# Hybrid encoder trunk on eight cores: mixer A's key copies moved ahead, an output projection's tiles reordered, two ScalarE steps moved ahead, and the odd layer's values computed first, for all heads at once

## The chip, the cores and the metric

The kernel runs on all 8 cores of one Trainium2 chip. A core has TensorE (PE in the profile; its weight loads are PEld), VectorE (DVE), ScalarE (ACT), GpSimd (POOL) and SyncE (SP), which here does little but issue transfers on DMA queue q1. The metric is the device time of the slowest core, in microseconds (us). Before the change it is 464.52 us, the median of 3 runs (464.02 to 464.58).

## The reference

The input is a sequence of 512 tokens of width 1024, seen as a grid of 8 rows by 64 columns. There are two layers, each a mixer and a feed-forward part, with a residual around each, and a final norm; everything is float32. Cut to what matters:

```python
h = x
# layer 0 (even): mixers A and B side by side, one output projection
z = rmsnorm(h, g_ev) @ w_in
o_a = mla_attention(...)        # 8 heads, keys and values from a rank-128 row
o_b = dilated_attention(...)    # 8 heads, three dilations
h = h + concat([o_a, o_b]) @ w_out
h = h + (silu(n0 @ w_gate) * (n0 @ w_up)) @ w_down      # n0 = rmsnorm(h), D_FF = 2816
# layer 1 (odd): mixer C
qkv = rmsnorm(h, g_od) @ w_qkv                          # 1024 -> 3 * 16 heads * 64
o_c = neighbourhood_attention(q, k, v, rpb)             # all 8 rows x 16 columns, clamped
h = h + o_c @ w_out_c
h = h + (silu(n1 @ w_gate1) * (n1 @ w_up1)) @ w_down1
return rmsnorm(h, g_fin)
```

## The kernel before

**Cores.** Each core owns 64 tokens (8 columns by 8 rows, `NQ`). Until the odd layer's keys and values it works on its window of 184 tokens (`W`: its columns and the 15 around them, by 8 rows), since mixer C needs those neighbours; after mixer C it works on its 64 tokens alone. Cores exchange nothing, so each streams all weights through itself.

**Chunks and slots.** Weights come from memory as chunks of 512 KB (256 KB in the first phases) in a fixed order, `CHUNKS`, through one DMA queue. `SLOTS` is the list of TensorE's steps, one chunk a slot: the phases of mixers A and B (`ckv` ... `A`, `B`), `eo` (output projection of layer 0, 8 chunks), `u0` (gate and up, 44), `d0` (down, 22), `c` (mixer C's keys, queries and values, one chunk each for each of 8 pairs of heads: 24), `oo` (its output projection, 8), `u1` (44) and `d1` (22). Every engine runs through the same slots in a loop of its own; `tile_at(s, lag)` and `pair_at(s, lag)` say which attention tile or pair of heads a step behind by `lag` slots is for, and within a slot the order of the calls is the engine's order.

**Precision.** Where a product must be more exact than one pass, a weight chunk is split in two: ScalarE copies the rounded high part (`copy` in `split(c)`, L892, tiles `w_hi` or `wf_hi`) and VectorE subtracts it for the low part (L1171, `w_lo`, `wf_lo`). The activations have a high and a low part too. With windows of 184 tokens, `pair_product` (L513) takes both parts of the activations as one operand of 368 columns:

```python
mm(halves(dst[:, 0:2 * n], n), lhs[0], pair, start=first, stop=False, skip_group_check=True)
return mm(dst[:, 0:n], lhs[1], pair[:, 0, :], start=False, stop=final, skip_group_check=True)
```

so the weights are the stationary operand and the result has features as rows; the second half of the bank (activation's low part times the high weights) is copied out by ScalarE and added by VectorE. `product` (L505) makes the same three terms as three matmuls (L509, L510, L511 are its lines) with any operand stationary. `own_product` (L671, L672) serves `oo`, `u1` and `d1` from the raw chunks without a split.

**Mixer A and B.** A tile is one block of scores: TensorE scores (L569), ScalarE exponentials (L918), POOL the division (L1525), TensorE turns (L577), ScalarE the copy `pt` (L892), TensorE the outputs (L596). `keys_a(i)` are ScalarE's two copies of mixer A's keys out of the banks that the next A or B chunk needs; they stand in the second half of ScalarE's slot, after `turned`, the output copy and `split`. TensorE's chunk of kind B that follows (L747) waits for them. `swapped` (tile `sw`) is the copy for the rotary part, which POOL works on next.

**Mixer C.** For each pair of heads, three chunks: keys (8 pairs of matmuls as above), queries (8 small matmuls, L796, for the own 64 tokens) and values (as the keys). The values come out with features as rows and must be turned: `v_low` copy, `values_c` on VectorE (L1333, L1335), `values_c` on TensorE (transposes, L619), `values_c` on ScalarE. The norm's root of layer 1 (`root(rms_b...)`, a Sqrt, whose table is loaded first) and VectorE's reciprocal follow after slot ("c", 1), since every key, query and value is multiplied by it.

**Places for the weights.** Chunks lie in regions of the local memory: `NEAR` (5 places), `EARLY` (12), `MIDDLE` (4), `TOP` (2), and three that other data hold at first and that open later: `LATE` (9 places) at the end of `d0`, `RING` (8) when mixer C's chunks are used, `LAST` (3) near it:

```python
OPENS = {NEAR: -1, EARLY: AT["eo", 7] + 2, LATE: AT["d0", FT - 1] + 2, RING1: AT["c", 23] + 1, RING2: AT["c", 23] + 1,
         LAST: AT["c", 21] + 10, MIDDLE: AT["d0", 0] + 3, TOP: -1}
```

SyncE issues the loads in the order of the chunks, so a load that waits for its region holds all that follow. `LATE` also waits for the odd layer's sum of squares, which it must not overwrite.

Of the kernel before, what the change touches and what calls it, by code (L numbers as in the profile page):

```python
# [26 lines left out]
P = 128  # L27
# [36 lines left out]
def _slots():  # L64
# [5 lines left out]
    s += [("c", i) for i in range(24)] + [("oo", i) for i in range(7)] + [None, ("oo", 7)]  # L70
# [49 lines left out]
OPENS = {NEAR: -1, EARLY: AT["eo", 7] + 2, LATE: AT["d0", FT - 1] + 2, RING1: AT["c", 23] + 1, RING2: AT["c", 23] + 1,  # L120
         LAST: AT["c", 21] + 10, MIDDLE: AT["d0", 0] + 3, TOP: -1}
# [3 lines left out]
def freed(c):  # L125

    if c in WIDE_NO:
        return SLOT_OF[c] - 1
    return SLOT_OF[c] + 1


def _places():
# [4 lines left out]
    for c in range(U0, len(CHUNKS)):  # L137
        first = min(range(len(free)), key=lambda k: free[k])
# [33 lines left out]

LANDINGS = []
# [5 lines left out]

def _split_slot(c):  # L180
# [4 lines left out]
    before, n = raw_before(c), WIDE_NO[c]  # L185
    after = 0 if before is None else SLOT_OF[before] + 2
# [11 lines left out]

X_PARTS = [(0, 1), (1, 2), (2, 4), (4, 6), (6, 8)]
# [6 lines left out]
SUM_AT = {n: i + 1 for i, n in enumerate(["ev", "col", "kv", "q", "f0", "od", "f1"])}  # L206


def build(nc, xT, gains, consts, tabK, tabA, tabB, tabBq, lnc, cmask, bias, fin_rows, streams, out):
    ctx = ExitStack()  # L210
    with ctx:
# [66 lines left out]
        with attention:  # L278
# [21 lines left out]
        xo = o[:].rearrange("p k w -> p (k w)")[:, S:2 * S].rearrange("p (k n) -> p k n", n=NQ)  # L300
        second_ring = ExitStack()
# [15 lines left out]
        with late:  # L317
# [11 lines left out]
        K_BANK, V_BANK, SC_C, TURN_C, Q_BANK = 0, 2, 4, 5, 6  # L329
        OWN, LAST_NORM, DOWN = (1, 2), 3, 6  # L330
# [9 lines left out]
        chunk_used, ss_done, score_done, pt_done, pv_done, vt_done, eo_done, turned_done, hidden_turned, q_turned = [sem(n) for n in (  # L340
            "chunk_used ss_done score_done pt_done pv_done vt_done eo_done turned_done hidden_turned q_turned").split()]

        w_hi_ready, xn_hi_done, sq_act, root_done, csq_done, cn_hi_done, kpe_low, kpe_act, vA_done, vB_act, kA_done, swap_done, \
            exp_done, pt_act, o_act, xb_act, sqb_done, gate_low_done, silu_done, up_low_done, h_high, k_low_done, q_rows_done, v_low_done, vC_done, ptC_done, oP_act, half_act, y_squared, fin_act, \
            own_silu_done = [sem(n) for n in (
                "w_hi_ready xn_hi_done sq_act root_done csq_done cn_hi_done kpe_low kpe_act vA_done vB_act kA_done swap_done "
                "exp_done pt_act o_act xb_act sqb_done gate_low_done silu_done up_low_done h_high k_low_done q_rows_done v_low_done vC_done ptC_done oP_act half_act y_squared fin_act "
# [1389 lines left out]
```

## Time and profile before

| | us |
|---|---|
| median of 3 runs | 464.52 |
| lowest, highest | 464.02, 464.58 |
| the profiled execution's own time | 463.85 |
| its longest span (core 7) | 461.8 |
| the other cores' spans | 459.1 to 461.7 |
| PE busy on core 7 | 433.8 (94%) |
| DVE, ACT busy | 268.8 (58%), 227.6 (49%) |
| q1's share of the 16 DMA engines | 70.8% |

The profile is of one execution. A span is from a core's first to its last instruction; 2.05 us of the profiled execution lie outside core 7's. The granted TensorE clock is 1.000 on core 7 and at least 0.993 on every core. All times within the program below are from the start of core 7's span.

### The profile page before, as it was taken

To read this page: it belongs to the slowest core of one execution; us is meant where nothing else is said; L and a number is where in the kernel's file an instruction comes from. 1 tells how busy PE (TensorE), PEld (TensorE's weight loads), DVE (VectorE), ACT (ScalarE), POOL (GpSimd) and SP (SyncE) were. 2 spreads that over 40 slices of the span, in tenths; PEclk is the share of its full clock that TensorE was granted. 3 is DMA by queue.
4 is the path that set the end of the run, shared out by engine and by line. 5 is a ranking of instruction groups with operands and counts; after the bars stand their busy time and mean duration, and the time that the engine had idled before them with its cause. 6 is when DMAs were issued, how large, how long until landed. Compare 5 with 4: busy or idle time off the path is not lost.

```text
span 461.5 us, 7348 instructions; the slowest of 8 cores (459.1 to 461.8 us)
## 1 busy us (share of the span) xinstructions
PE 434.8 (94%) x2754; PEld 348.5 (76%) x2754; DVE 268.8 (58%) x447; ACT 227.7 (49%) x406; POOL 60.9 (13%) x66
## 2 busy tenths in 40 slices
PE   2899999998989989999999999999899999899995
PEld 1688877766668979999999999999789994333531
DVE  1978556666544274799988885666657662312101
ACT  3744465756363365667667663555555642401201
POOL 2110413352334000140000000001100000000000
PEclk9999999999999999999999999999999999999999
DMA  8983233110153759999998779977699999999992
GB/s 215 314 275 108 69 97 97 46 46 1 45 152 125 227 193 307 318 354 318 322 366 262 240 224 287 320 222 225 173 309 333 342 320 267 330 341 342 304 335 69
DMA packets 33602, 106.61 MB, mean 231 GB/s; under 512 B 3936, under 2 KB 5728, under 8 KB 33568
## 3 DMA queue, kind: packets, MB, share of 16 engines
q1 hardware_dynamic: 32672, 104.72, 71.6%
q10 hardware_dynamic: 896, 1.44, 1.0%
q8 instruction: 22, 0.36, 0.3%
q14 instruction: 12, 0.10, 0.1%
HBM read 105.88 MB, written 0.26 MB: 230 GB/s over the span
## 4 chain that ended last, share of the span: by engine, by line
PE 83%; ACT 5%; DVE 4%; issue 3%; DMA 2%; POOL 1%; SPq 0%; ACTq 0%; DVEq 0%
PE ps L516 24%; PE ps L671 13%; PE ps L517 10%; PE ps L509 4%; PE ps L510 4%; PE ps L511 4%; PE ps L757 4%; PE ps L577 2%; PE ps L596 2%; PE ps L796 2%; DMA x_all<-in_xT 2%; PE ps L569 2%; ACT w_hi L892 1%; ACT sw L892 1%; PE ps L672 1%
## 5 line engine op out<-in xcount | busy, mean ns | idle before, releaser
L516 PE MATMUL ps<-xb,w_hi 128*128 128x368 f32 x240 | 70.6, 362 | 1.9 <-DVE w_lo L1171 0.9
L516 PE MATMUL ps<-xb,wf_hi 128*128 128x368 f32 x240 | 70.2, 361 | 0.8 <-DVE xb L1275 0.5
L517 PE MATMUL ps<-xb,w_lo 128*128 128x184 f32 x240 | 59.5, 248 | 0.0
L517 PE MATMUL ps<-xb,wf_lo 128*128 128x184 f32 x240 | 59.2, 247 | 0.0
L1171 DVE TENSOR_TENSOR w_lo<-w_raw,w_hi 128x512 fp32r<-128x512 f32 (+2 forms) x36 | 34.5, 962 | 22.6 <-ACT w_hi L892 22.5
L516 PEld LDWEIGHTS ps<-xb,w_hi 128*128 128x128 f32 x240 | 45.2, 188 | 3.0 <-DVE w_lo L1171 1.9
L516 PEld LDWEIGHTS ps<-xb,wf_hi 128*128 128x128 f32 x240 | 45.1, 188 | 1.4 <-DVE xb L1275 0.7
L517 PEld LDWEIGHTS ps<-xb,w_lo 128*128 128x128 f32 x240 | 45.9, 191 | 0.0
L517 PEld LDWEIGHTS ps<-xb,wf_lo 128*128 128x128 f32 x240 | 45.9, 191 | 0.0
L892 ACT ACTIVATE w_hi<-w_raw 128x512 fp32r<-128x512 f32 (+2 forms) x36 | 26.5, 743 | 12.6 <-PE ps L517 6.0
L1171 DVE TENSOR_TENSOR w_lo<-w_early,w_hi 128x1024 fp32r<-128x1024 f32 x21 | 26.4, 1260 | 7.6 <-ACT w_hi L892 7.6
L1525 POOL TENSOR_TENSOR p<-p,small 128x512 f32<-128x512 f32 x24 | 25.7, 1079 | 33.7 <-DVE small L1196 33.7
L1171 DVE TENSOR_TENSOR wf_lo<-w_early,wf_hi 128x1024 fp32r<-128x1024 f32 x22 | 27.4, 1255 | 4.5 <-ACT wf_hi L892 4.5
L509 PE MATMUL ps<-xn_hi,w_hi 128*128 128x512 f32 x40 | 19.7, 492 | 10.1 <-DVE xn_lo L1370 9.9
L516 PE MATMUL ps<-h,w_hi 128*128 128x368 f32 x96 | 27.6, 359 | 0.3 <-DVE w_lo L1171 0.3
L892 ACT ACTIVATE wf_hi<-w_early 128x1024 fp32r<-128x1024 f32 x22 | 22.9, 1051 | 2.7 <-PE ps L517 2.4
L517 PE MATMUL ps<-h,w_lo 128*128 128x184 f32 x96 | 23.8, 248 | 0.0
L892 ACT ACTIVATE w_hi<-w_early 128x1024 fp32r<-128x1024 f32 x21 | 22.0, 1053 | 2.7 <-PE ps L517 2.2
L516 PE MATMUL ps<-h,wf_hi 128*128 128x368 f32 x80 | 22.9, 358 | 0.2 <-DVE wf_lo L1171 0.2
L757 PEld LDWEIGHTS ps<-o,w_raw 128*128 128x128 f32 x128 | 20.1, 190 | 3.9 <-issue 3.9
L757 PE MATMUL ps<-o,w_raw 128*128 128x184 f32 x128 | 21.4, 320 | 1.3 <-issue 0.7
L509 PEld LDWEIGHTS ps<-xn_hi,w_hi 128*128 128x128 f32 x40 | 8.3, 208 | 16.6 <-issue 12.3
(275 smaller groups left out, 993.9 us busy)
## 6 DMA issues: line engine op xcount, KB each, us to landing
w_early<-in_w_u SPq DMA_DIRECT2D x36, 512.0 KB, 15.0
w_early<-in_w_d SPq DMA_DIRECT2D x24, 512.0 KB, 12.2
w_raw<-in_w_u SPq DMA_DIRECT2D x19, 512.0 KB, 10.9
w_early<-in_w_c SPq DMA_DIRECT2D x12, 512.0 KB, 7.1
w_raw<-in_w_d SPq DMA_DIRECT2D x11, 512.0 KB, 9.8
w_late<-in_w_u SPq DMA_DIRECT2D x10, 512.0 KB, 17.2
w_raw<-in_w_B SPq DMA_DIRECT2D x16, 256.0 KB, 2.9
w_raw<-in_w_eo SPq DMA_DIRECT2D x8, 512.0 KB, 4.8
```

Source lines behind the costliest of these rows:

```text
L509: mm(dst, lhs[0], rhs[0], start=first, stop=False, **kw)
L510: mm(dst, lhs[0], rhs[1], start=False, stop=False, **kw)
L511: return mm(dst, lhs[1], rhs[0], start=False, stop=final, **kw)
L516: mm(halves(dst[:, 0:2 * n], n), lhs[0], pair, start=first, stop=False, skip_group_check=True)
L517: return mm(dst[:, 0:n], lhs[1], pair[:, 0, :], start=False, stop=final, skip_group_check=True)
L569: last = mm(dst, qB[:, buf, Q_LO[r]:Q_LO[r] + P], kB[:, buf, :], start=True, stop=True)
L577: last = nc.tensor.transpose(ps[:, PTB + t % 2, k * P:(k + 1) * P], p[:, t % 4, k * P:(k + 1) * P], ident)
L671: mm(ps[0:NQ, bank, 0:n], lhs, w[:, 0:n], start=first, stop=final)
L757: last = mm(ps[:, m // 2, (m % 2) * W:(m % 2 + 1) * W], raw_tile(c, j), o[:, k, :], start=(k == 0 and m % 2 == 0), stop=(k == 7), skip_gro ...
L892: return nc.scalar.activation(out, in_, ACT.Copy, scale=scale)
L1171: return tt(out, full, high.bitcast(F32), sub)
L1525: tt(pu, pu, rden[:, t:t + 1].to_broadcast([P, n]), mul).then_inc(norm_done, 1)
```

## The change

It has five parts.

1. **Mixer A's keys.** `keys_a` moves from the second half of ScalarE's slot to its head, behind the exponentials and ahead of `turned`, the output copy and `split`.
2. **`eo`'s tiles.** In the first chunk, the two tiles of bank 1 (m = 2, 3) come last, and only they wait for `swap_done` 8, the others for 7. The last two tiles of chunk 6 are done with chunk 7, behind the last outputs.
3. **"Third high part".** `split(U0 + 2)` is called right behind `split(U0 + 1)`.
4. **Root's table.** Behind the slot of ("eo", 7) ScalarE takes a square root of one column, so that the Sqrt table is loaded before `split` and before layer 0's feed-forward root.
5. **Odd layer.** `SLOTS` has 8 value chunks `cv` first, then 16 chunks `c` (for each pair of heads queries, then keys). Value chunk k takes, for all 16 heads, the k-th 128 rows of the weights (a strided view of eight loaded chunks, so all eight must have landed before the first split, and their places, `EARLY` 0 to 7, come free with the last one's split). The activations are stationary and the weights move, 512 columns at a time; tokens are the rows, so nothing is turned. The low parts of the activations lie in another order of tokens (own 64 last first), so that the last 64 of the high part and the first 64 of the low part stand side by side as one operand of 128 columns: one matmul makes both. `norm_column` fetches the root per token; ScalarE and VectorE scale the values out in six operations. The pair loop has 2 slots a pair instead of 3; `v_low`, `values_c` on three engines and their buffers go. The regions' openings follow: `RING` after `c` 15. `oo`'s empty slot stands one chunk earlier.

The core of the diff:

```diff
-    s += [("c", i) for i in range(24)] + [("oo", i) for i in range(7)] + [None, ("oo", 7)]
+    s += [("cv", k) for k in range(KT)] + [("c", i) for i in range(16)]
+    s += [("oo", i) for i in range(6)] + [None, ("oo", 6), ("oo", 7)]
...
-OPENS = {NEAR: -1, EARLY: AT["eo", 7] + 2, LATE: AT["d0", FT - 1] + 2, RING1: AT["c", 23] + 1, RING2: AT["c", 23] + 1,
-         LAST: AT["c", 21] + 10, MIDDLE: AT["d0", 0] + 3, TOP: -1}
+OPENS = {NEAR: -1, EARLY: AT["eo", 7] + 2, LATE: AT["d0", FT - 1] + 2, RING1: AT["c", 15] + 1, RING2: AT["c", 15] + 1,
+         LAST: AT["c", 14] + 10, MIDDLE: AT["d0", 0] + 3, TOP: -1}
...
+LOADS = list(range(len(CHUNKS)))
+_cv, _kq = CHUNK["cv", 0], CHUNK["c", 0]
+LOADS[_cv:_kq + 5] = [*range(_kq, _kq + 5), *range(_cv, _kq)]
...
+EO_ORDER = [list(range(8 * i, 8 * i + 8)) for i in range(8)]
+EO_ORDER[0] = [0, 1, 4, 5, 6, 7, 2, 3]
+EO_ORDER[7] = EO_ORDER[6][6:] + EO_ORDER[7]
+EO_ORDER[6] = EO_ORDER[6][:6]
...
                     if i == 0:
-                        pe.wait_ge(swap_done, 8)
-                    for j in range(8):
-                        k, m = EO_TILES[8 * i + j]
+                        pe.wait_ge(swap_done, 7)
+                    for n in EO_ORDER[i]:
+                        k, m = EO_TILES[n]
+                        if i == 0 and m == 2:
+                            pe.wait_ge(swap_done, 8)
...
+                elif phase == "cv":
+                    pe.wait_ge(xb_low, KT + i + 1)
+                    hi, lo = parts(c)
+                    for g in range(2):
+                        w = slice(g * S, (g + 1) * S)
+                        product(ps[0:V1, V_BANK + g, :], (xb[:, i, 0, 0:V1], xb[:, i, 1, NQ:W]), (hi[:, w], lo[:, w]), i == 0, i == KT - 1)
+                        both = xb[:, i, :, :].rearrange("p z n -> p (z n)")[:, V1:W + NQ]
+                        mm(ps[:, V_BANK + 2 + g, :], both, hi[:, w], start=(i == 0), stop=False)
+                        last = mm(ps[:, V_BANK + 2 + g, :], both, lo[:, w], start=False, stop=(i == KT - 1))
...
                 t = tile_at(s, 1)
                 if t is not None:
                     exps(t)
+                if past(s)[0] == "A":
+                    keys_a(past(s)[1])
                 t = tile_at(s, 3)
                 if t is not None and t % 3 != 1:
                     turned(t)
...
+                if past(s) == ("eo", 7):
+                    nc.scalar.activation(row_scale, gain[:, EPS_COL:EPS_COL + 1], ACT.Sqrt)
                 for c in SPLIT_AT.get(s, ()):
-                    split(c)
+                    if c != U0 + 2:
+                        split(c)
+                    if c == U0 + 1:
+                        split(c + 1)
...
-                if phase == "A":
-                    keys_a(i)
...
+                if past(s) == ("cv", 7):
+                    act.wait_ge(chunk_used, after_chunk("cv", 7))
+                    act.wait_ge(odcol_done, 1)
+                    copy(vC[0:V1, 0, :], ps[0:V1, V_BANK, :], rcol_c[0:V1, 0:1]).then_inc(vC_act, 1)
+                    for m in (2, 3):
+                        copy(vC[HD:P, m, :], ps[HD:P, V_BANK + m, :], rcol_c[HD:P, 1:2]).then_inc(vC_act, 1)
```

**The order on ScalarE around the last mixer A chunk.** `kA` are `keys_a`'s copies, `pt` the turned exponentials, `w_hi` a split's high part, `sw` the rotary copy. Before:

```order
L918 ACTIVATE p,small<-ps,small 128x512
L892 ACTIVATE pt<-ps 128x4x128
L892 ACTIVATE w_hi<-w_raw 128x512
L892 ACTIVATE kA<-ps 64x512 x2
L892 ACTIVATE sw<-ps 32x512 x4
```

and after, at the same place:

```order
L973 ACTIVATE p,small<-ps,small 128x512
L946 ACTIVATE kA<-ps 64x512 x2
L946 ACTIVATE pt<-ps 128x4x128
L946 ACTIVATE w_hi<-w_raw 128x512
L946 ACTIVATE sw<-ps 32x512 x4
```

The two key copies pass one `pt` copy and one split.

**The order on ScalarE where `eo` ends and `u0` begins.** `sq_b` and `xb` are the residual's squares and high parts, `rms_b` the root, `by_low` the gate's low half. Before:

```order
L951 ACTIVATE sq_b<-x_res 128x368
L892 ACTIVATE w_hi<-w_raw 128x1024
L908 ACT_TABLE_LOAD
L908 ACTIVATE rms_b<-ps,gain 128x184
L892 ACTIVATE by_low<-ps 128x368
```

and after:

```order
L1006 ACTIVATE sq_b<-x_res 128x368
L1112 ACT_TABLE_LOAD
L1112 ACTIVATE small<-gain 128x1
L946 ACTIVATE w_hi<-w_raw 128x1024
L963 ACTIVATE rms_b<-ps,gain 128x184
L946 ACTIVATE by_low<-ps 128x368
```

The table load passes the split; the third high part stands where it stood.

**The order on TensorE in mixer C**, between two chunks of keys or values in the steady part (`pC`, after it `bt`: exponentials to be turned; `kC`: scores; L796, L849: a queries chunk; `vT`: values to be turned; `ptC`: outputs; `q_rows`, after it `o`: queries to be turned). Before, between the keys and the values of a pair:

```order
L517 MATMUL ps<-xb,wf_lo 128x184
L626 MATMUL ps<-cst,pC 92x128 x2
L610 MATMUL ps<-kC,qC 128x184
L796 MATMUL ps<-w_early,o 64x128 x8
L619 MATMUL ps<-cst,vT 92x128 x2
L516 MATMUL ps<-xb,wf_hi 128x368
```

and between that and the next chunk of the kind:

```order
L516 MATMUL ps<-xb,wf_hi 128x368
L517 MATMUL ps<-xb,wf_lo 128x184
L639 MATMUL ps<-ptC,vC 64x64 x4
L604 MATMUL ps<-cst,q_rows 128x64
L516 MATMUL ps<-xb,w_hi 128x368
```

and after, between one pair's keys and the next pair's:

```order
L644 MATMUL ps<-cst,o 128x64
L650 MATMUL ps<-kC,o 128x184
L849 MATMUL ps<-w_top,o 64x128 x8
L680 MATMUL ps<-ptC,vC 64x64 x4
L664 MATMUL ps<-cst,bt 120x128
L665 MATMUL ps<-cst,bt 64x128
L552 MATMUL ps<-xb,w_hi 128x368
L553 MATMUL ps<-xb,w_lo 128x184
```

A pair now has one chunk of 8 times two matmuls (L552, L553) instead of two, and no transposes of values (L619).

## Rows read from the trace of the kernel before

**Rows 1.** The page's part 1: busy us (share of the span) and instructions.

```profile
PE 433.8 (94%) x2754; PEld 347.5 (75%) x2754; DVE 268.8 (58%) x447; ACT 227.6 (49%) x406; POOL 60.8 (13%) x66
```

**Rows 2.** Timeline around mixer A's last chunk: ACT, then PE (start, length, engine, [idle before]).

```profile
108.22 0.60 ACT L892 ACTIVATE pt<-ps 128x512 f32<-128x512 f32 x1 [2.42 <-PE ps L577]
...
109.24 1.18 ACT L892 ACTIVATE kA<-ps 64x512 f32<-64x512 f32 x2
...
110.52 1.49 PE L747 MATMUL ps<-xq,w_raw 128*128 128x184 f32 x8 [1.47 <-issue]
...
115.24 0.66 PE L577 MATMUL ps<-cst,p 128*128 128x128 f32 x4 [0.69 <-POOL p L1525]
```

**Rows 3.** Timeline where `eo` begins: PE, then ACT.

```profile
137.53 2.73 PE L757 MATMUL ps<-o,w_raw 128*128 128x184 f32 x16 [0.73 <-issue]
140.55 1.47 PE L596 MATMUL ps<-pt,vA 128*64 128x184 f32 x16 [0.29 <-issue]
...
139.88 0.58 ACT L892 ACTIVATE pt<-ps 128x512 f32<-128x512 f32 x1
```

**Rows 4.** Timeline where `eo` ends: PE, then DVE.

```profile
165.89 2.73 PE L757 MATMUL ps<-o,w_raw 128*128 128x184 f32 x16 [0.61 <-DVE o L1385]
...
165.40 0.35 DVE L1385 COPY o<-ps 64x184 f32<-64x184 f32 x1
```

**Rows 5.** Timeline of the feed-forward root of layer 0: ACT, DVE, PE.

```profile
177.83 1.06 ACT L892 ACTIVATE w_hi<-w_raw 128x1024 fp32r<-128x1024 f32 x1 [4.94 <-PE ps L517]
178.91 1.28 ACT L908 ACT_TABLE_LOAD   x1
...
178.92 1.23 DVE L1171 TENSOR_TENSOR w_lo<-w_raw,w_hi 128x1024 fp32r<-128x1024 f32 x1 [5.99 <-ACT w_hi L892]
180.65 1.30 DVE L1180 RECIPROCAL rms_b<-rms_b 128x184 f32<-128x184 f32 x1 [0.51 <-ACT rms_b L908]
...
184.29 0.44 PE L516 MATMUL ps<-xb,w_hi 128*128 128x368 f32 x1 [0.88 <-DVE w_lo L1171]
```

**Rows 6.** TensorE's timeline: two steps of a three-term product, and one pair of mixer C.

```profile
117.30 0.40 PE L509 MATMUL ps<-xn_hi,w_hi 128*128 128x512 f32 x1
...
118.00 0.40 PE L509 MATMUL ps<-xn_hi,w_hi 128*128 128x512 f32 x1
...
364.06 0.51 PE L610 MATMUL ps<-kC,qC 128*128 128x184 f32 x2
...
365.52 0.42 PE L619 MATMUL ps<-cst,vT 128*92 128x128 f32 x2
...
368.09 0.45 PE L639 MATMUL ps<-ptC,vC 92*64 92x64 f32 x8
...
371.24 0.51 PE L610 MATMUL ps<-kC,qC 128*128 128x184 f32 x2
```

**Rows 7.** Stretches of core 7: start:end and length; busy of PE, PEld, DVE, ACT, POOL; clock, DMA share, GB/s.

```profile
323.90:392.40 68.50, 65.95 (x550) 54.78 (x548) 39.61 (x100) 34.39 (x84) 5.32 (x10) 1.00 0.87 289
382.00:386.00 4.00, 4.00 (x28) 1.88 (x26) 1.82 (x8) 1.62 (x6) 0.00 (x0) 1.00 0.45 146
```

**Rows 8.** The queue of weights: issues of `w_late` and `w_ring`, and q1 over 334 to 382.

```profile
328.99 5.04 SPq L481 DMA_DIRECT2D w_late<-in_w_oo  x8
...
L481 SPq DMA_DIRECT2D w_ring<-in_w_u x8: 328/494/1539, 382.5 to 387.1; - x8
...
DMA to landing us min/median/max: 5.0/9.5/13.4
...
q1 hardware_dynamic: 4321, 15.73, 98.1%
```

**Rows 9.** The last chunks of weights, `w_raw` over 430 to 462.

```profile
L671 PE MATMUL ps<-w_raw,hP x10: 592/592/592, 450.2 to 455.8; 128*64 128x512 f32 x10
...
L481 SPq DMA_DIRECT2D w_raw<-in_w_d x3: 1145/1692/1699, 431.4 to 434.3; - x3
...
DMA to landing us min/median/max: 19.0/19.1/19.5
```

More of the change, by code:

```diff
@@ L137, in _places @@
     for c in range(U0, len(CHUNKS)):
-        first = min(range(len(free)), key=lambda k: free[k])
+        if CHUNKS[c][0] == "cv":
+            first = [(region, n) for _, region, n in free].index((EARLY, CHUNKS[c][1]))
+        else:
+            first = min(range(len(free)), key=lambda k: free[k])
         _, region, n = free[first]
@@ L487, in _ @@
                 sp.dma_start(x_all[:, a:b, :], xT[:, a:b, :]).then_inc(x_landed[n], 16)
-            for c in range(3, len(CHUNKS)):
+            for c in LOADS[3:]:
                 load(c)
@@ L635, in outputs_c @@
                     pe.wait_ge(oP_dve, q)
-                for k in range(2):
+                else:
+                    pe.wait_ge(vC_act, 3)
+                    pe.wait_ge(vC_dve, 3)
+                g, r = divmod(q, 4)
+                for plane, rows, a in ((g, slice(0, V1), 0), (2 + g, slice(0, HD), P)):
                     for hd in range(2):
-                        c = slice(k * P + hd * HD, k * P + (hd + 1) * HD)
-                        last = mm(ps[hd * HD:(hd + 1) * HD, OB, hd * HD:(hd + 1) * HD], vC[0:KC, q % 2, c], ptC[0:KC, q % 2, c],
-                                  start=(k == 0), stop=(k == 1))
+                        h = slice(hd * HD, (hd + 1) * HD)
+                        last = mm(ps[h, OB, h], vC[rows, plane, r * P + hd * HD:r * P + (hd + 1) * HD],
+                                  ptC[rows, q % 2, a + hd * HD:a + (hd + 1) * HD], start=(a == 0), stop=(a == P))
                 last.then_inc(pv_done, 1)
@@ L894, in split @@
             def split(c):
-                act.wait_ge(landed[raw_place(c)[0]], LANDINGS[c])
+                for e in range(c, CV_LAST + 1) if CHUNKS[c] == ("cv", 0) else (c,):
+                    act.wait_ge(landed[raw_place(e)[0]], LANDINGS[e])
                 if parts_free(c):
@@ L1274, in residual_low @@
                     dve.wait_ge(xb_act, KT * n + m + 1)
-                    stt(out=dst[:, 1, :], in0=x[:, m, :], scalar=gain[:, g:g + 1], in1=dst[:, 0, :].bitcast(F32), op0=mul, op1=sub
-                        ).then_inc(xb_low, 1)
+                    for a, b, to in ((0, V1, NQ), (V1, W, 0)) if n else ((0, W, 0),):
+                        last = stt(out=dst[:, 1, to:to + b - a], in0=x[:, m, a:b], scalar=gain[:, g:g + 1],
+                                   in1=dst[:, 0, a:b].bitcast(F32), op0=mul, op1=sub)
+                    last.then_inc(xb_low, 1)
             def gate(q):
@@ L1312, in keys_c @@
                 k = kC[:, q % 2, :]
-                tt(k, ps[:, K_BANK + q % 2, 0:W], k_low[:], add).then_inc(k_sum, 1)
+                tt(k, ps[:, K_BANK[q % 2], 0:W], k_low[:], add).then_inc(k_sum, 1)
                 dve.wait_ge(k_sum, q + 1)
```

222 lines of the change are left out of this document (112 added, 110 removed).

## The prediction

> **What bounds the kernel now.** I read the page's first part, then TensorE's timeline for its gaps, then stretches of the odd layer, then the queue of weights. TensorE is busy 94% [rows 1], so time comes back where it has a gap ahead of it or less to do, and only if nothing else holds the end. The gaps that the change touches are few: 1.47 and 0.69 us near mixer A's last chunk [rows 2], 0.73 and 0.29 at the head of `eo` [rows 3], 0.61 near its end [rows 4], 0.88 at the first root of the feed-forward part [rows 5], and 2.55 us spread over mixer C with `oo`, which last from 323.9 to 392.4 with 65.95 busy [rows 7].
>
> The second thing to see is the queue of weights. Once `LATE` opens at 328.99, q1 moves 15.73 MB in 48 us at 98.1% of the DMA engines [rows 8]: 328 GB/s, 1.60 us for a chunk of 0.524 MB. TensorE eats `u1` and `d1` faster than that; it lives on the stock of chunks. At 382.5 the ring's eight loads are issued, late: the first needs 5.0 us to land [rows 8], and from 382 to 386 the share is 0.45 at 146 GB/s [rows 7]. From 387.5 (382.5 + 5.0) the 42 last chunks land one per 1.61 us: the last is issued at 434.3 and lands 19.0 to 19.1 later, 453.4 [rows 9], and (453.4 - 387.5) / 41 = 1.61. The last chunk's first matmul is at about 455.3, one half chunk ahead of the last one at 455.8 [rows 9]. So the whole queue is only 1.9 us ahead of TensorE at the end. This number decides what the odd layer's part is worth.
>
> **The change, part by part.** *Keys of mixer A.* Before mixer A's last chunk's follower, L747 stands still for 1.47 us until 110.52. ScalarE was idle 2.42 us until 108.22 and then did the turned copy, a split and only then `kA`, 109.24 to 110.42 [rows 2]. Called first, `kA` falls into that idle time, and the gap closes. The split and `sw` behind it come 1.18 us earlier. But 4.7 us later TensorE waits 0.69 us for POOL's division, which stands behind POOL's step on `sw` [rows 2]; that chain moves with `sw`, so its end comes 1.18 earlier, and TensorE, which reaches it 1.47 earlier, waits for it again. I give the place 1.2. For the other three A chunks I found a small gap only at one and take 0.2. Sum 1.4; bounds 0.7 (the turned copy and outputs now wait for `kA`) and 2.2 (both gaps gone).
>
> *First chunk of `eo`.* It starts 0.73 us late, for `swap_done` 8. With only 7 asked it starts earlier, but the outputs behind its 16 matmuls already wait 0.29 us for `pt`, copied 139.88 to 140.46 [rows 3], and nothing moves that copy. What is gained at the head is waited for there: 0, between 0 and 0.7. *Last tiles of chunk 6 behind the outputs:* the wait of 0.61 us is for VectorE's copy at 165.40 [rows 4], which queues behind a low part of 1.22 us (such a part is L1171 in rows 5) and not for the outputs alone. 0, between 0 and 0.6. *Third high part:* the order of both engines is as before; 0 by construction.
>
> *Root's table.* The load of 1.28 us stands at 178.91 between the split and the root [rows 5]. In its new place it falls into the 4.94 us of idle ahead of 177.83. Then the root could be 1.28 earlier, but VectorE's reciprocal also waits for the low part of 178.92 + 1.23 = 180.15, instead of 180.65, and it must still do the reciprocal, two products and the next low part ahead of TensorE's 184.29. So 0.5 of the 0.88 us returns; the high part of that chunk comes 1.28 earlier and adds nothing. I take 0.55, between 0 and 0.9.
>
> *Odd layer on TensorE.* Added: 8 chunks of values with 2 x 5 matmuls of 512 columns, 80. Three such steps start 0.70 us from one to the next, 117.30 to 118.00, 0.233 each [rows 6]: 18.7 us. Removed, per pair of heads: the transposes and the one chunk of values (or keys, they are alike), from 365.52 to 368.09, 2.57 us [rows 6]: 8 x 2.57 = 20.6. Net 1.9 less. A pair takes 371.24 - 364.06 = 7.18 us now [rows 6] and would take 4.6. The idle 2.55 us [rows 7] lie at the first pairs, where scores wait for keys that wait for root, reciprocal and splits. After the change all of that happens behind 18.7 us of value chunks that need neither. I let it go entirely: 1.9 + 2.5 = 4.4 us for TensorE alone. Against it, ScalarE and VectorE have a cycle per pair: keys' copy, split (1.06), low part (1.23) [rows 5], queries, keys, minima, exponentials, turned copies. I add it up to 4.8 to 4.95 from rows like these, over the 4.6: up to 8 x 0.3 = 2.4 us of waits for TensorE. They matter only if TensorE still sets the end.
>
> *Odd layer in the queue.* `LATE` still opens behind a sum of squares: two value chunks are 4.7 us, against a keys and a queries chunk with the sum, 5.1, now; with the sum behind them about 0.5 later. One of mixer C's chunks has moved behind that opening: `EARLY` 0 to 7 are held until the last value split, so one chunk more, 75 instead of 74: 1.6 us. `RING` opens after 16 chunks that end some 15 us earlier than the queue gets there, so the hole at 382 to 386 closes: 4 x (1 - 146/328) = 2.2. Last landing: 453.4 + 0.5 + 1.6 - 2.2 = 453.3. TensorE, 4.4 us ahead, would want the last chunk at 450.9, gets it at 453.3 and starts it then, instead of at 455.3: 2.0, and with about 0.1 from landing to first matmul the odd layer gives 1.9. The queue opens relative to `d0`'s end, so the 1.95 of the first parts adds to it whole.
>
> The sum: 1.4 + 0 + 0.55 + 1.9 = 3.85. The profiled execution took 463.85; 460.0 after. The median of the runs stands 0.67 above that execution: 460.7.
>
> One rule would put the end elsewhere. The row shows 328 GB/s on core 7 at a share of 98.1% [rows 8]. The Trainium skill ("HBM Reference", "Specifications (TRN2)") says that with both cores of a pair streaming, each gets about 358 GB/s; by that, an estimate, a chunk would take 1.46 us and TensorE would keep the end, as in rival 1. The trace does not agree with that figure, and the sum goes by the row.
>
> **The rivals.** *1. TensorE keeps the end.* If 74 intervals in a row, without the hole, run at 1.57 or less, the last landing is 2.2 us or more earlier and TensorE's 4.4 count. For it: fewer splits at once on the memory in mixer C, and part of the 1.61 may be the issues' own waiting for places. Against: two long stretches agree on 1.60 and 1.61 [rows 8, 9]. Then 1.95 + 4.4 = 6.35, 457.5 own, 458.2 median; with some waits of the ScalarE and VectorE cycle, 459.
>
> *2. The early gains don't arrive and the cycle in mixer C costs.* Each early gap has a second waiter right behind it [rows 2, 3, 5]. With half of 1.95 lost, and 1 us of the odd layer's, the gain is 2: 462.5. For it: three of four places show the second wait at 0.29 to 0.69 us. Against: rows 2 show ScalarE idle for 2.42 us.
>
> *3. Slower: the queue is the bound, and its rate is a little worse.* It now carries one chunk more with no slack at its end. Every 0.01 us per chunk costs 0.74 us; the whole gain of 3.85 is gone at 1.60 + 3.85/74 = 1.652, 317 GB/s. At 1.68, 312 GB/s, 5.9 us are lost against 3.85 gained: 466.6. For it: the stretch 323.9 to 392.4 as a whole shows 289 GB/s at a share of 0.87 [rows 7], 332 when filled up to 1.00, so nothing in rows 7 to 9 is that slow; other loads at the same time could be. Against: the same kinds of chunks go through the same queue, at 1.61 to the very end.
>
> *4. It does nothing:* the first two orders show that the steps moved, and mixer C's order that a chunk per pair is gone; only the third high part does nothing, and it is costed so.
>
> **How the numbers follow.** Forecast (the queue sets the end, early parts pay): 0.50, own range 459.4 to 462.0 from the early parts' bounds and 1.59 to 1.62 a chunk. Rival 1: 0.22, 457.5 to 459.4. Rival 2: 0.18, 462.0 to 464.5. Rival 3: 0.08. The rest, 0.02, is even further down. About 0.2%, 0.9 us, is what a measurement of this kernel can tell from no change. Leaving out half of rival 3 and the outer parts of rival 1 and 2 gives 457.8 to 463.6. Faster by over 0.2% (below 463.6): 0.50 + 0.02 + 0.22 + 0.12 = 0.86; within it 0.08 (0.06 of rival 2, 0.02 of rival 3); slower 0.06.
>
> **What the profile after would show.** Right: no gap of over 0.5 us at L747's follower near 110; `eo` starts earlier and its outputs wait about 1 us; a table load ahead of the split near 177, and a wait of about 0.3 where 0.88 was; 80 value matmuls in 18.7 us; pairs every 4.6 to 4.95 us; no dip of q1 where the ring's loads are; TensorE waits for DMA at the last two to five chunks of `d1`, 2 us in all; last landing about 451.3 (453.3 less 1.95) from the span's start. Wrong: no such waits and a last landing well ahead of its use (rival 1); q1 below 317 GB/s with the waits for DMA growing to 4 us and more (rival 3); long waits for `k_low` or `kC` in the pairs that reach the end. The prediction is most at risk in the rate per chunk and in what is left of TensorE's lead after the pair cycle.

## The result, and the profile after

The changed kernel takes 460.88 us (median of 6 runs, 460.26 to 461.21) against 464.55 for the kernel before (6 runs): ratio 0.9922, 95% interval 0.9905 to 0.9939, so 3.6 us faster. 460.7 was forecast. Run again beside later kernels it took 461.04, ratio 0.9930 (0.9905 to 0.9954). A few executions (one of `k12_after`, 509.94 us, and one of `k4_odd`, 496.83, among them) had the cores of one die at a lower granted clock, and no time or ratio given here counts them. The profiled execution took 460.52; its cores' spans are 456.2 to 458.7. Where a core stands in that list changes with each execution: the first `cq` matmul starts anywhere from 21.3 to 24.6 us after a core's first instruction. So I compare stretches, each from one matmul to another of the same core; they agree between cores and executions within about 0.1 us where no clock and no slow low part (last section) disturbs them.

| stretch, us (median of 8 cores) | before | after | forecast |
|---|---|---|---|
| first matmul of `cq` (L710, after: L751) to first of `u0` | 145.71 | 144.55 | 144.3 |
| first matmul of `u0` to `d0` | 103.6 to 104.6 | 103.1 to 104.2 | 0.55 less |
| last matmul of `d0` to first of `oo` | 59.33 | 55.64 | |
| first to last matmul of `oo` | 8.79 | 10.36 | |
| last matmul of `d0` to first of `u1` | 71.07 | 68.97 | 66.7 |
| `d1`, first to last matmul | 20.24 | 20.23 to 21.53 | 22.6 |

The expectation of `k1_keys` below calls the start of the first stretch "first L747"; its 145.7 us count from `cq`'s first matmul. From the first L747 (and its like after) they are 99.77 and 98.62, the same difference.

The page's first part, of core 5, answers to [rows 1]: the share is the same; this core's span is 458.7.

```profile
PE 432.7 (94%) x2696; PEld 345.2 (75%) x2696; DVE 268.0 (58%) x444; ACT 225.9 (49%) x410; POOL 60.5 (13%) x66
```

Timeline of core 5 around mixer A's last two chunks (PE; ACT; PE), against [rows 2]:

```profile
92.99 0.38 PE L632 MATMUL ps<-pt,vA 128*64 128x184 f32 x2 [0.71 <-issue]
...
106.42 1.20 ACT L946 ACTIVATE kA<-ps 64x512 f32<-64x512 f32 x2 [0.44 <-PE ps L547]
108.40 0.60 ACT L946 ACTIVATE pt<-ps 128x512 f32<-128x512 f32 x1 [0.79 <-PE ps L613]
...
114.33 0.33 PE L613 MATMUL ps<-cst,p 128*128 128x128 f32 x1 [1.32 <-POOL p L1574]
```

`kA` now lies in ScalarE's idle time and L747's gap of 1.47 us is gone. Two waits took its place: 0.71 us at the A chunk before, where the outputs wait for a turned copy that comes later (the run `k1_keys` shows why), and 1.32 instead of 0.69 at the turns.

Timeline of core 5 at the head and the end of `eo` (PE), against [rows 3, 4]:

```profile
135.71 2.66 PE L800 MATMUL ps<-o,w_raw 128*128 128x184 f32 x16
139.62 1.47 PE L632 MATMUL ps<-pt,vA 128*64 128x184 f32 x16 [1.25 <-issue]
...
164.96 2.73 PE L800 MATMUL ps<-o,w_raw 128*128 128x184 f32 x16 [0.41 <-DVE o L1428]
167.94 0.41 PE L552 MATMUL ps<-xb,w_hi 128*128 128x368 f32 x1 [0.26 <-DVE xb L1328]
```

The head's wait of 0.73 became 0.96 more at the outputs. At the end, the wait for VectorE's copy is shorter by 0.20, and that for the first residual parts, right behind, fell from 0.87 (in the trace before) to 0.26; `k2_eo` shows that only the second is a gain.

The root (ACT; PE), core 5, against [rows 5]:

```profile
171.35 1.28 ACT L1112 ACT_TABLE_LOAD   x1
...
177.44 0.42 ACT L963 ACTIVATE rms_b<-ps,gain 128x184 f32<-128x184 f32 x1
...
182.15 0.44 PE L552 MATMUL ps<-xb,w_hi 128*128 128x368 f32 x1 [0.29 <-DVE w_lo L1223]
```

The table load is out of the way and 0.88 is 0.29, as forecast.

The odd layer on core 7 as a stretch (columns as in [rows 7]), from `d0`'s end until shortly before `u1`:

```profile
320.42:388.94 68.52, 66.41 (x496) 52.27 (x494) 38.27 (x94) 32.81 (x88) 5.40 (x10) 1.00 0.89 289
```

One pair of heads of mixer C on core 7, against [rows 6]. `bt` are the exponentials, `ptC` the turned copies, `cm` the keys' low part, the first `o` VectorE's queries, `kC` keys and, on PE, scores. ACT and DVE in order, then PE:

```profile
360.91 0.45 ACT L1034 ACTIVATE bt<-bt,small 128x184 f32<-128x184 f32 x1 [2.54 <-DVE small L1386]
361.36 0.41 ACT L946 ACTIVATE ptC<-ps 120x128 f32<-120x128 f32 x2
361.67 0.36 ACT L946 ACTIVATE cm<-ps 128x64 f32<-128x64 f32 x2
362.03 1.06 ACT L946 ACTIVATE w_hi<-w_raw 128x1024 fp32r<-128x1024 f32 x1
363.12 1.23 DVE L1223 TENSOR_TENSOR w_lo<-w_raw,w_hi 128x1024 fp32r<-128x1024 f32 x1 [1.21 <-ACT w_hi L946]
364.38 0.46 DVE L1379 TENSOR_TENSOR o<-ps,rms_q 64x64 f32<-64x64 f32 x2
364.86 0.35 DVE L1367 TENSOR_TENSOR kC<-ps,cm 128x184 f32<-128x184 f32 x1
365.52 0.34 DVE L1386 CUSTOM_DVE_ANT_0 bt<-ps,bt 128x184 f32<-128x184 f32 x1
365.90 0.45 ACT L1034 ACTIVATE bt<-bt,small 128x184 f32<-128x184 f32 x1 [2.65 <-DVE small L1386]
...
361.02 0.55 PE L650 MATMUL ps<-kC,o 128*128 128x184 f32 x2
366.01 0.55 PE L650 MATMUL ps<-kC,o 128*128 128x184 f32 x2 [0.26 <-DVE small L1386]
370.99 0.55 PE L650 MATMUL ps<-kC,o 128*128 128x184 f32 x2 [0.25 <-DVE small L1386]
```

This is a loop of ScalarE and VectorE: exponentials, copies, split, low part, queries, keys, minima, and the next exponentials, which waited 2.65 us for the minima. Once round is 365.90 - 360.91 = 4.99 us, and TensorE's scores come every 4.99 and 4.98. TensorE waits for the loop, though only 0.25 of it is shown as idle; more of it lies in the matmul ahead of the scores (L644), which starts 0.61 us before them here and 0.19 in `k11_split_first`. The loop sets only the later pairs: from one pair's scores to the next's it is 4.06, 4.45, 4.76, 4.99, 4.98 and 4.56 us.

The end on core 2, the core that waited longest (PE, then SP's last issue):

```profile
449.15 0.64 PE L712 MATMUL ps<-w_raw,hP 128*64 128x512 f32 x1
...
450.80 0.64 PE L712 MATMUL ps<-w_top,hP 128*64 128x512 f32 x1 [0.58 <-DMA w_top<-in_w_d]
...
452.04 0.64 PE L712 MATMUL ps<-w_late,hP 128*64 128x512 f32 x1 [0.16 <-DMA w_late<-in_w_d]
...
432.67 1.29 SPq L517 DMA_DIRECT2D w_late<-in_w_d  x1
```

The last load lands at 452.00, 0.04 ahead of its use. From `oo`'s first chunk (335.00) the 73 that follow come every 1.60 us, on core 7 (332.80 to 449.45) too. Cores 1, 2, 5 and 6 take their last chunk within 0.05 us of its landing and have lost 0.05 to 1.3 us to such waits; on cores 0, 3, 4 and 7 it had landed 0.3 to 1.1 us before. In the profiled execution of `k12_after`, the same kernel, `d1` takes 20.23 to 20.31 us on seven cores and 20.58 on one: there such waits cost 0.35 us at most. The hole at the ring's loads is gone: on core 7 each stretch of 8 us from 334 to 446 has a DMA share of 0.96 or more.

### The profile page after: what moved, and what is told of

It is laid out like the page before. It is cut to its first block, busy times and chain, and to the rows that moved or that the text cites. A ratio compares the mean times of both kernels' runs of the same rounds, so it can differ in the third digit from the quotient of the medians.

```text
span 458.7 us, 7206 instructions; the slowest of 8 cores (456.2 to 458.7 us)
## 1 busy us (share of the span) xinstructions
PE 432.7 (94%) x2696; PEld 345.2 (75%) x2696; DVE 268.0 (58%) x444; ACT 225.9 (49%) x410; POOL 60.5 (13%) x66
## 4 chain that ended last, share of the span: by engine, by line
PE 75%; DVE 6%; ACT 6%; DMA 6%; issue 5%; POOL 1%; ACTq 1%; SPq 0%; DVEq 0%
PE ps L552 19%; PE ps L712 10%; PE ps L553 8%; PE ps L545 5%; PE ps L546 5%; PE ps L547 5%; DMA w_late<-in_w_d 4%; PE ps L800 4%; PE ps L613 2%; PE ps L632 2%; ACT w_hi L946 2%; PE ps L605 2%; DMA x_all<-in_xT 2%; ACT sw L946 1%; PE ps L713 1%
## 5 line engine op out<-in xcount | busy, mean ns | idle before, releaser
L552 PE MATMUL ps<-xb,wf_hi 128*128 128x368 f32 x208 | 60.7, 360 | 1.2 <-DVE wf_lo L1223 0.7
L552 PE MATMUL ps<-xb,w_hi 128*128 128x368 f32 x208 | 61.0, 361 | 0.7 <-DVE w_lo L1223 0.3
L553 PE MATMUL ps<-xb,w_lo 128*128 128x184 f32 x208 | 51.5, 248 | 0.0
L553 PE MATMUL ps<-xb,wf_lo 128*128 128x184 f32 x208 | 51.4, 247 | 0.0
L552 PEld LDWEIGHTS ps<-xb,wf_hi 128*128 128x128 f32 x208 | 39.1, 188 | 2.1 <-DVE wf_lo L1223 1.7
L552 PEld LDWEIGHTS ps<-xb,w_hi 128*128 128x128 f32 x208 | 39.1, 188 | 1.8 <-DVE w_lo L1223 1.1
L553 PEld LDWEIGHTS ps<-xb,wf_lo 128*128 128x128 f32 x208 | 39.8, 191 | 0.0
L553 PEld LDWEIGHTS ps<-xb,w_lo 128*128 128x128 f32 x208 | 39.8, 191 | 0.0
L1223 DVE TENSOR_TENSOR w_lo<-w_early,w_hi 128x1024 fp32r<-128x1024 f32 x24 | 30.0, 1255 | 9.8 <-ACT w_hi L946 9.8
L552 PE MATMUL ps<-h,w_hi 128*128 128x368 f32 x96 | 27.6, 358 | 0.3 <-DVE w_lo L1223 0.3
L553 PE MATMUL ps<-h,w_lo 128*128 128x184 f32 x96 | 23.8, 248 | 0.0
L552 PE MATMUL ps<-h,wf_hi 128*128 128x368 f32 x80 | 22.9, 358 | 0.2 <-DVE wf_lo L1223 0.2
L1548 DVE SCALAR_TENSOR_TENSOR own_hid<-ps,small,own_silu 64x512 f32<-64x512 f32 (+1 forms) x6 | 4.2, 708 | 28.1 <-ACT own_silu L1199 28.1
## 6 DMA issues: line engine op xcount, KB each, us to landing
w_late<-in_w_u SPq DMA_DIRECT2D x9, 512.0 KB, 18.9
```

The source lines that it names most:

```text
L1223: return tt(out, full, high.bitcast(F32), sub)
```

## The experiments

**Each early part alone, and the odd layer alone.** Four kernels, run against the kernel before.

`k1_keys`: the kernel before with

```diff
+                if past(s)[0] == "A":
+                    keys_a(past(s)[1])
                 t = tile_at(s, 3)
...
-                if phase == "A":
-                    keys_a(i)
```

> The kernel before with the keys of mixer A copied first, and nothing else. Measured inside the trace, from TensorE's first matmul of mixer A's and B's raw chunks (first L747) to the first matmul of u0: 145.7 us before. Theory 1 (the forecast): the gap of 1.47 us goes and only part of it comes back, 1.4 us less, 144.3. Theory 2 (the waits are displaced: turned copies and POOL's division come later or stay, and TensorE reaches them sooner): 0.4 us less, 145.3, with gaps ahead of the outputs of mixer A (about 0.7) and ahead of the turns near 114 us (about 1.3). Whole time: 463.1 by theory 1, 464.1 by theory 2, against 464.5.

Measured: 463.87 us, ratio 0.9992 (0.9977 to 1.0007). The stretch is 145.19 on every core within 0.05: 0.52 us less. The two new waits are there (core 7, PE):

```profile
92.09 0.38 PE L596 MATMUL ps<-pt,vA 128*64 128x184 f32 x2 [0.72 <-issue]
...
113.44 0.33 PE L577 MATMUL ps<-cst,p 128*128 128x128 f32 x1 [1.32 <-POOL p L1525]
```

Theory 2 holds: of 1.47 us about two thirds are lost elsewhere. The loss comes first, at the A chunk before. Core 7 (ACT; PE) of the kernel before, then ACT of this one:

```profile
88.78 2.39 ACT L892 ACTIVATE sw<-ps 32x512 f32<-32x512 f32 x4
92.81 1.47 PE L596 MATMUL ps<-pt,vA 128*64 128x184 f32 x16
...
86.05 1.20 ACT L892 ACTIVATE kA<-ps 64x512 f32<-64x512 f32 x2 [0.40 <-PE ps L511]
88.13 2.39 ACT L892 ACTIVATE sw<-ps 32x512 f32<-32x512 f32 x4
```

`kA` waits there for its bank (0.40 us), and the output copy and the split, which used to run meanwhile, now run behind it. Counted from `cq`'s first matmul (23.77 and 22.48), `sw` starts at 65.65 instead of 65.01, and the outputs at 69.61 instead of 69.04: 0.57 us lost. At the last A chunk the turns that wait for POOL start at 90.96 instead of 91.47, so that place by itself gave 1.1.

`k2_eo`: the kernel before with `EO_ORDER` and `eo`'s loop of the changed kernel.

> The kernel before with the tiles of eo reordered alone (bank 1 last in the first chunk; the last two tiles of chunk 6 behind the last outputs). Same stretch, 145.7 us before. Theory 1 (the forecast): 0, since the outputs wait for the turned copy and the last chunk for VectorE's copy. Theory 2: the first part gives nothing, but at the end of eo the two tiles fill the wait for VectorE's copy (0.61 to 0.4) and the wait of 0.87 us ahead of u0 shrinks to 0.25, because the last residual group is ready earlier relative to TensorE: 0.8 us less, 144.9.

Measured: 464.23, ratio 0.9995 (0.9982 to 1.0008); the stretch 145.09, 0.62 us less. The waits are 1.26, 0.41 and 0.25 us, as in the changed kernel. Core 7 (DVE; PE) of the kernel before, then of this one (PE; DVE; PE):

```profile
166.63 1.23 DVE L1171 TENSOR_TENSOR wf_lo<-w_raw,wf_hi 128x1024 fp32r<-128x1024 f32 x1 [0.88 <-ACT wf_hi L892]
169.50 0.41 PE L516 MATMUL ps<-xb,w_hi 128*128 128x368 f32 x1 [0.87 <-DVE xb L1275]
...
163.97 2.73 PE L763 MATMUL ps<-o,w_raw 128*128 128x184 f32 x16 [0.41 <-DVE o L1395]
164.09 1.22 DVE L1181 TENSOR_TENSOR wf_lo<-w_raw,wf_hi 128x1024 fp32r<-128x1024 f32 x1 [0.26 <-ACT wf_hi L902]
166.96 0.41 PE L520 MATMUL ps<-xb,w_hi 128*128 128x368 f32 x1 [0.25 <-DVE xb L1285]
```

Theory 2 holds, but for its size: the head gives nothing, and at the end one of its two gains came. Counted from `cq`'s first matmul (23.77 and 21.83), the 16 tiles that wait for VectorE's copy start at 142.14 instead of 142.12, so the shorter wait is no gain. But the outputs ahead of them are done 0.61 earlier, and with them ScalarE's output copy, the split behind it, its low part on VectorE (142.26 instead of 142.86) and the first residual parts: `u0` starts 0.61 earlier.

`k3_table`: the kernel before with

```diff
+                if past(s) == ("eo", 7):
+                    nc.scalar.activation(row_scale, gain[:, EPS_COL:EPS_COL + 1], ACT.Sqrt)
                 for c in SPLIT_AT.get(s, ()):
```

> The kernel before with the Sqrt table loaded ahead of the split, alone. Measured from the first matmul of u0 to the first of d0: about 104.0 us before. Theory 1 (the forecast): the wait of 0.88 us shrinks to about 0.3, 0.55 us less in the stretch. Theory 2: the wait comes back at the next matmuls that need the hidden part, 0.1 or less in the stretch.

Measured: 463.71, ratio 0.9993 (0.9977 to 1.0008). From `u0`'s first matmul to the one behind this wait, 14.79 us became 14.21 (core 7), and the wait 0.88 became 0.29: 0.58. The whole stretch to `d0` varies by about a microsecond between cores (103.1 to 104.1 here), so its median says little. Its shortest on any core does: 103.62 to 103.65 in each of the four traces without this part, 103.03 to 103.20 in each of the eight with it. Theory 1 holds.

`k4_odd`: the changed kernel with these three undone.

> The changed kernel with the three early parts undone: the odd layer's values first and stacked, alone. Measured from d0's last matmul to u1's first: 71.1 us before. Theory 1 (the forecast): TensorE saves 4.4 us, 66.7, the queue of weights takes 2.4 of them back at the end (waits for DMA of 2 us and more at the last chunks on every core), gain 2.0 in time, 462.6. Theory 2: TensorE itself saves only 2.1 us, 69.0, since a pair of heads takes 4.75 to 5.0 us instead of 4.6 (turned exponentials and outputs in unequal parts of 120 and 64 rows, and VectorE's minima), and the queue takes 0 to 1.3 us more on some cores: gain 1.5 to 2.0, 462.5 to 463.0. The times hardly differ; the stretch and the waits at the last chunks do.

Measured: 462.66, ratio 0.9963 (0.9948 to 0.9978), 1.7 us. The third high part stays as in the changed kernel. From `d0`'s last matmul to `u1`'s first 68.96 on every core: TensorE saves 2.1 us, not 4.4, and the waits at the last chunks are 0 to 0.2 us. Theory 2 holds. The parts add up: 0.52 + 0.62 + 0.58 + 1.7 = 3.4, against 3.6 measured for all.

**Does the queue bound the end?** `k5_less` and `k6_later`, both from the changed kernel:

```diff
+                if phase == "d1" and 8 <= i < 16:
+                    sp.dma_start(raw(c)[:, 0:4 * P], streams[phase][i][:, 0:4 * P]).then_inc(landed[place], 16)
+                else:
```

> The changed kernel, but of eight of the last 22 chunks (down projection of layer 1, chunks 8 to 15) only the first half of the columns is loaded, so these products use stale weights: the queue carries four chunks less, 6.4 us. Theory 1 (the forecast's step): TensorE is 2.4 us ahead of the queue at the end, so without the queue as a bound the time falls by 2 us or more, to about 458.5. Theory 2 (TensorE saved only 2.1 us and arrives with the queue): the last d1 matmuls lie 20.24 us behind the first on every core instead of up to 21.5, and the time falls by 0 to 0.6, to 460.3 to 460.9.

This kernel leaves out half of the columns of eight chunks, so its output is not the program's, and only its time counts. Measured: 460.50 us, ratio 0.9922 (0.9900 to 0.9944). `d1` takes 20.24 on every core, and the last load lands 5 to 8 us ahead of its use; the time is that of the changed kernel within its uncertainty. TensorE was not 2.4 us ahead of the queue.

```diff
                     sp.wait_ge(ss_done, SUM_AT["od"])
+                    sp.wait_ge(chunk_used, after_chunk("cv", 2))
```

> The changed kernel with the LATE places opened only behind value chunk 2, 2.3 us later. Both theories of the forecast's end say that the queue has no slack: if it is within 0 to 1.1 us of TensorE on every core, the last landing moves by 2.3 and the time by 1.2 to 2.3 us, to about 462.5, with waits of 1.2 to 3.5 us at the last chunks. Rival: the queue catches up, its rate being set by how many loads stand in it, and less than 0.5 us is lost, 461.0.

Measured: 462.80, ratio 0.9969 (0.9957 to 0.9981), 1.9 us slower than the changed kernel. `d1` takes 20.5 to 23.2 us. Core 5, the longest (PE):

```profile
450.57 0.64 PE L713 MATMUL ps<-w_raw,hP 128*64 128x512 f32 x1 [1.56 <-DMA w_raw<-in_w_d]
...
454.34 0.64 PE L713 MATMUL ps<-w_late,hP 128*64 128x512 f32 x1 [0.19 <-DMA w_late<-in_w_d]
```

So the queue has no slack worth naming either: 2.3 us later in gives 1.9 later out. Queue and TensorE end together.

**What makes a pair 4.99 us?** `k7_scores2` gives the scores two banks in turn:

```diff
-                pe.wait_ge(min_done, NT + q)
-                mm(ps[:, SC_C, 0:W], qC[:, q % 2, :], kC[:, q % 2, :], start=True, stop=True).then_inc(score_done, 1)
+                if q == 1:
+                    pe.wait_ge(vC_act, 3)
+                    pe.wait_ge(vC_dve, 3)
+                pe.wait_ge(min_done, NT + max(q - 1, 0))
+                mm(ps[:, (SC_C, 2)[q % 2], 0:W], qC[:, q % 2, :], kC[:, q % 2, :], start=True, stop=True).then_inc(score_done, 1)
```

(VectorE's minima read the same two banks in turn.)

> The changed kernel with mixer C's scores in two banks in turn, so that they no longer wait for VectorE's minima of the pair before. Theory 1 (that wait is why a pair takes 4.98 us and not 4.73): the waits of 0.25 us at the scores of the later pairs go, d0's last matmul to u1's first falls from 68.97 to about 68.3, the time by 0 to 0.6, less on the cores that wait for the queue. Theory 2 (ScalarE's and VectorE's cycle sets the pair): the wait moves to the keys of the pair, the stretch stays within 0.15 of 68.97.

Measured: 460.99, ratio 0.9932 (0.9910 to 0.9953); the stretch 68.84, 0.13 less. The later pairs stay as they were (core 1, PE, then DVE):

```profile
366.39 0.58 PE L653 MATMUL ps<-kC,o 128*128 128x184 f32 x2
...
371.38 0.58 PE L653 MATMUL ps<-kC,o 128*128 128x184 f32 x2
...
370.98 0.35 DVE L1372 TENSOR_TENSOR kC<-kC,rms_b 128x184 f32<-128x184 f32 x1
```

4.99 again, and the scores start 0.05 us behind the end of the pair's keys. Theory 2 holds: the wait moved along the loop.

`k9_both` adds to this that `LATE` opens at `d0`'s end (only the places that lie over the squares still wait for the sum):

```diff
+            h = allocate(ffn0, "h", [P, FT, 2, W], F32R)
             sq_b = allocate(ffn0, "sq_b", [P, 4, 2 * W])
-            h = allocate(ffn0, "h", [P, FT, 2, W], F32R)
...
-                    sp.wait_ge(ss_done, SUM_AT["od"])
+                    if (PLACE[c][1] + 1) * 8 * P > FT * 2 * W:
+                        sp.wait_ge(ss_done, SUM_AT["od"])
```

> The changed kernel with scores in two banks and with the LATE places opened at d0's end, not behind the odd layer's sum: the squares now lie above the hidden parts, and only the last two places wait for the sum. The queue opens 5.5 us earlier, so no core should wait at the last chunks. Theory 2 of the other runs: the stretch of the odd layer gives 0 to 0.7, the end 0.3 to 1.3 on the cores that waited; together 0.5 to 1.3 us, 459.6 to 460.4. If the queue had been the bound with 2.4 us in TensorE's hand: 458.

Measured: 460.41, ratio 0.9918 (0.9901 to 0.9935). SP issues `oo`'s chunks at 323.07 on core 5 (328.53 in the changed kernel):

```profile
323.07 5.77 SPq L518 DMA_DIRECT2D w_late<-in_w_oo  x8
```

and no core waits at the end (20.24 everywhere). This takes the queue out of the question, and 460.88 became 460.41 (0.9922 became 0.9918): less than the intervals can tell, at the upper end of the 459.6 to 460.4 expected.

`k11_split_first` shortens the loop. ScalarE does the split before the keys' low copies and the head's output copy:

```diff
-                q = pair_at(s, 2)
-                if q is not None:
-                    keys_low(q)
-                q = pair_at(s, 10)
-                if q is not None:
-                    heads_c(q)
...
                     if c == U0 + 1:
                         split(c + 1)
+                q = pair_at(s, 2)
+                if q is not None:
+                    keys_low(q)
+                q = pair_at(s, 10)
+                if q is not None:
+                    heads_c(q)
```

> As the kernel with two score banks and LATE opened at d0's end, and in the pair loop ScalarE does the split before the keys' low copies and the head's output copy (0.57 us). If the loop over exponentials, turned copies, split, low part, queries, keys and minima is what makes a pair 4.99 us long, it falls to about 4.4, below TensorE's own 4.73; then pairs take 4.75, d0's last matmul to u1's first falls from 68.84 to 68.1 to 68.4, and the time by 0.4 to 0.7 against that kernel (460.4), to 459.8. If TensorE's own work makes the 4.99: no change.

Measured: 459.06 us, ratio 0.9886 (0.9866 to 0.9906), and the stretch is 67.38 on every core: 1.46 us less than `k9_both` by this alone, more than the 0.4 to 0.7 expected. Core 3, ACT, then PE:

```profile
361.66 0.45 ACT L1038 ACTIVATE bt<-bt,small 128x184 f32<-128x184 f32 x1 [1.84 <-DVE small L1390]
...
362.42 1.05 ACT L950 ACTIVATE w_hi<-w_raw 128x1024 fp32r<-128x1024 f32 x1
363.37 0.36 ACT L950 ACTIVATE cm<-ps 128x64 f32<-128x64 f32 x2
...
366.28 0.45 ACT L1038 ACTIVATE bt<-bt,small 128x184 f32<-128x184 f32 x1 [1.92 <-DVE small L1390]
...
362.48 0.53 PE L654 MATMUL ps<-kC,o 128*128 128x184 f32 x2
367.14 0.53 PE L654 MATMUL ps<-kC,o 128*128 128x184 f32 x2
```

On core 3 a pair now takes 4.66 us, and TensorE shows no wait at the scores. Once round the loop is 366.28 - 361.66 = 4.62 us, not the 4.4 expected, so loop and TensorE are now about as long as each other, and which of them would give first isn't shown. This version beats both kernels: 5.3 us under the one before.

`k12_after` is the changed kernel again, run beside `k11_split_first`.

> The changed kernel again, unaltered, on the same chip and against the same runs as the one before it in this list. Expected: a ratio of 0.992, and 460.9.

Measured: 461.04, ratio 0.9930 (0.9905 to 0.9954), 2.0 us above `k11_split_first`.

## Why the prediction came out right, step by step

The number was right, 460.7 against 460.88, and several steps under it were not.

- **Keys, 1.4 forecast, 0.52 measured: too high.** At the last A chunk 1.2 was forecast and 1.1 came (`k1_keys`): the gap closed, and the chain behind `sw` set the new end, as said. The error lies in the 0.2 for the other A chunks. At the one before the last, `kA` in its new place waits for its bank and holds up the output copy, the split, `sw` and the turned copy, and 0.57 us were lost there. "The turned copy and outputs now wait for `kA`" stood only in the bounds, and even these (from 0.7) missed it.
- **`eo`, 0 forecast, 0.62 measured: too low.** The head behaved as said, wait for wait. At VectorE's copy the last tiles gave nothing, as said too. The 0.6 came at a wait that I had not listed, TensorE's 0.87 us for the first residual parts of `u0`, right behind: it hangs on a split that follows the outputs, and these came earlier. I had looked at the row that the edit touches and not at the next.
- **Table, 0.55 forecast, 0.58 measured; third high part, 0 and nothing seen.**
- **TensorE in the odd layer, 4.4 forecast, 2.1 measured: the step that failed.** The idle time, of which I wrote "I let it go entirely", did go, but for the 0.52 us at the later scores: the start-up waits are gone. The 4.6 us pair is nearly reached in `k11_split_first`, at 4.66. But the pair cycle of ScalarE and VectorE, added up to 4.8 to 4.95 and measured at 4.99, does set the pair, and I wrote of its waits "They matter only if TensorE still sets the end", and left them out of TensorE's lead. By the runs it costs 1.6 us (68.97 to 67.38). The other 0.7 of the 2.3 missing is work that the sum left out. I counted each matmul from its start to the next one's, less idle time, in the traces of the kernel before and of `k11_split_first`, where the loop no longer shows; the eight cores agree within 0.05 us. The 80 value matmuls take 18.9 us, close to the 18.7 forecast. But the outputs, now in unequal parts of 120 and 64 rows, take 3.92 us for all pairs instead of 2.76, and `norm_column` adds 0.41. Smaller differences, above all in the query steps, give 0.8 back. That the unequal parts make the outputs dearer wasn't tried by itself.
- **The queue, last landing 129.4 us behind `d0`'s last matmul forecast, 128.3 to 130.6 measured over the eight cores.** LATE's later opening, the chunk more, the closed hole and 1.60 us a chunk all held. The Trainium skill ("HBM Reference", "Specifications (TRN2)") gives about 358 GB/s for each core when both of a pair stream. The trace stays below it over the 73 chunks: 0.524 MB in 1.60 us is 328 GB/s.
- **Who sets the end.** Forecast: the queue, with TensorE 2.4 us ahead and waits of 2 us on every core. Measured: both at once, waits of 0 to 1.3 us, and none on half of the cores (in `k12_after` 0.35 at most); `k5_less` takes the queue away and gains nothing that can be measured. The odd layer was forecast at 1.9 by the queue's sum and came to 1.7 by TensorE's. The two limits lay so close that the right size came from the wrong one; that much of the number is luck.
- **The early parts together, 1.95 forecast, 1.72 measured:** two errors, of 0.9 and 0.6, with opposite signs.

Of the rivals, the first (TensorE keeps the end) was nearly right in its place and wrong in its size. The second named the cause, the cycle in mixer C, and put 1 us on it where it was 1.6, but its half of the early gains was not lost. The third, a slower queue, didn't come: the rate held at 1.60 us a chunk. How little there was to spare `k6_later` shows, where 2.3 us less head start for the queue gives up half of the gain.

## What to carry to other kernels

When two engines pass work to each other once per step, add up that loop and hold it against the bound engine's work for the same step before counting what the bound engine saves; a short visible wait at one instruction doesn't show its size, and giving the wait another buffer only moves it, while taking an operation out of the loop shortens it. After an edit that closes a gap, look at the next wait behind it and the one before it: here `eo`'s order was worth just such a wait. And an operation that is moved ahead on an engine in order can itself wait there, and hold up what used to run meanwhile: that took half of what the keys gave. Where queue and engine end together, helping one alone need not give anything: taking the queue's limit away gave nothing measurable here (`k5_less`).

## What the hardware showed besides

In the profiled execution of `k1_keys` the granted clock of cores 0 and 4 fell where TensorE had waited between `oo` and `u1` (0.98 and 0.85 us), and stayed low for some microseconds (core 0; columns as in [rows 7]):

```profile
392.00:396.00 4.00, 2.71 (x10) 1.17 (x12) 2.83 (x6) 1.94 (x3) 0.00 (x0) 0.81 0.97 342
396.00:400.00 4.00, 4.00 (x19) 1.61 (x17) 0.16 (x1) 0.46 (x3) 0.00 (x0) 0.77 1.02 303
```

0.81 and 0.77 are means of stretches at 2.4 and 1.2 GHz. From `u1`'s first matmul to `d1`'s both cores took 42.32 us instead of 40.62, 1.7 us, as much as the odd layer's gain. All cores of all traces have these two waits (0.89 to 0.98 and 0.85), and on no other did the clock fall there; what decides it isn't shown. The second is VectorE's low part of 1024 columns, which takes 1.22 us nearly everywhere and 2.0 two or three times in a row early in `u0`, on every core and in every kernel (core 5 of the changed one):

```profile
191.22 1.22 DVE L1223 TENSOR_TENSOR w_lo<-w_raw,w_hi 128x1024 fp32r<-128x1024 f32 x1
...
192.80 2.01 DVE L1223 TENSOR_TENSOR wf_lo<-w_early,wf_hi 128x1024 fp32r<-128x1024 f32 x1
...
192.39 6.43 POOL L1639 TENSOR_TENSOR bt<-cm,bt 128x368 f32<-128x368 f32 x4 [39.38 <-DMA cm<-in_cmask]
```

The last line goes with it: in these microseconds POOL works on mixer C's bias tables. Over the eight cores of the 12 traces, 226 of the 229 low parts that start while such an operation of POOL has 0.15 us or more to run take 2.0 us. None of the other 65 that meet one is longer than usual, nor is any of those that meet none; POOL's own operation takes up to 2.0 us instead of 1.3 when it starts second. No run moves POOL's work, so this is what goes together, not a tested cause. Where a core has three slow low parts TensorE waits 0.68 us, and that is part of why `u0` differs between cores.
